# Expert rows gated at the output copy and added to the residual rows by an accumulating scatter

### Which function is being tuned?

```python
def _moe(xn, w_router, b_router, w_gate_up, b_gate_up, w_down, b_down):
    ...
    logits = jnp.dot(xf, w_router, preferred_element_type=jnp.float32) + b_router.astype(jnp.float32)
    top_val, top_idx = lax.top_k(logits, TOP_K)                      # 4 of 32
    gates = jax.nn.softmax(top_val, axis=-1)
    ...
    xs = xf[tok]                                                     # rows sorted by expert
    hgu = lax.ragged_dot(xs, w_gate_up, group_sizes) + b_gate_up[e_sorted]
    gate = jnp.minimum(hgu[:, :D_FF], SWIGLU_LIMIT)
    up = jnp.clip(hgu[:, D_FF:], -SWIGLU_LIMIT, SWIGLU_LIMIT)
    act = (up + 1) * (gate * jax.nn.sigmoid(gate * SWIGLU_ALPHA))
    y = lax.ragged_dot(act, w_down, group_sizes) + b_down[e_sorted]
    y = y * gate_sorted[:, None].astype(y.dtype)
    out = jnp.zeros((t, d), y.dtype).at[tok].add(y)
    return out.reshape(b, s, d).astype(xn.dtype)

def reference(x, norm1_g, w_in, ...):
    ...                                                              # both mixers
    h = h + jnp.einsum('bse,ed->bsd', mixed, w_out[layer])
    hn = _rmsnorm(h, norm2_g[layer])
    h = h + _moe(hn, w_router[layer], b_router[layer], w_gate_up[layer],
                 b_gate_up[layer], w_down[layer], b_down[layer])
    return _rmsnorm(h, normf_g)
```

### Which lines change?

ScalarE's copy of the experts' output now multiplies each row by its gate, and the scatter adds the rows to `hidden` in DRAM instead of writing them to rows of their own. For that, routing stores the gates in DRAM and keeps one number per list entry (token times 4 plus choice); the experts stage gathers the gates of a slot's rows with one indirect DMA per tile, between GpSimd's activation pairs 2 and 3. Rows of a list that no token fills add into rows behind the 2048 of `hidden`. Combine neither loads expert rows nor multiplies by gates.

```diff
# routing
-            nc.gpsimd.iota(blank_i[:], pattern=[[2 * P, COLS]], base=2 * S * TOPK, channel_multiplier=2
+            nc.gpsimd.iota(blank_i[:], pattern=[[2 * P, COLS]], base=2 * S, channel_multiplier=2
...
+            sp.wait_ge(gates_ready, 1)
+            sp.dma_start(scratch["gates"].rearrange("(t p k) o -> p t (k o)", p=P, k=TOPK), gates[:]
+                         ).then_inc(gates_out, 16)
             sp.wait_ge(table_back, 16)
+            sp.wait_ge(gates_out, 16)
...
-            v.tensor_scalar(keep["tokens"][:], mark[:], -1.0, 0.0, ALU.add, ALU.max)
-            v.tensor_scalar(target[:], mark[:], 2.0 * TOPK, -2.0 * TOPK, ALU.mult, ALU.add)
+            v.tensor_scalar(target[:], mark[:], 2.0, -2.0, ALU.mult, ALU.add)
+            v.tensor_scalar(mark[:], mark[:], -1.0, 0.0, ALU.add, ALU.max)
...
-            c.then(v.tensor_tensor(target[:], target[:], picks[:], ALU.add))
+            v.scalar_tensor_tensor(keep["picks"][:], mark[:], float(TOPK), picks[:], ALU.mult, ALU.add)
# experts, GpSimd
                     g.indirect_dma_start(
-                        out=scratch["y"].rearrange("r (h c) -> (r h) c", h=2),
+                        out=scratch["h"].rearrange("r (h c) -> (r h) c", h=2),
                         out_offset=bass.IndirectOffsetOnAxis(ap=dest[:, j, half:half + 1], axis=0),
-                        in_=y[:, j, :], in_offset=None).then_inc(y_out, 16 if j < tiles - 1 else 16 * (ST - tiles + 1))
+                        in_=y[:, j, :], in_offset=None, compute_op=ALU.add).then_inc(y_out, 16 if j < tiles - 1 else 16 * (ST - tiles + 1))
+
+            def shares(s, tiles):
+
+                pool.wait_ge(pick_ready, s + 1)
+                pool.sem_inc(share_go, 1)
+                for j in range(tiles):
+                    g.indirect_dma_start(
+                        out=share[:, j:j + 1], out_offset=None, in_=scratch["gates"],
+                        in_offset=bass.IndirectOffsetOnAxis(ap=pick[:, j:j + 1], axis=0)
+                        ).then_inc(share_in, 16 if j < tiles - 1 else 16 * (ST - tiles + 1))
...
             def rest(s, width):
-                for pair in range(2, 4):
-                    activate(s, width, pair)
+                activate(s, width, 2)
+                shares(s, tile_count(width))
+                activate(s, width, 3)
                 for half in range(2):
                     scatter(s, half, tile_count(width))
# experts, ScalarE
                 act.wait_ge(y_out, OPEN_DMA + 16 * ST * (2 * s + dh))
+                if dh == 0:
+                    act.wait_ge(share_in, 16 * ST * s + 16 * ST)
                 for j in reversed(range(tiles)):
-                    nc.scalar.copy(y[:, j, :], psY[j][:]).then_inc(y_free, ST - tiles + 1 if j == tiles - 1 else 1)
+                    nc.scalar.mul(y[:, j, :], psY[j][:], share[:, j:j + 1]).then_inc(y_free, ST - tiles + 1 if j == tiles - 1 else 1)
# experts, VectorE
-                v.tensor_copy(idx[:], keep["tokens"][:, bass.ds(ST * s, ST)]).then_inc(idx_ready, 1)
+                v.tensor_scalar(idx[:], keep["picks"][:, bass.ds(ST * s, ST)], TOPK_BITS, None, ALU.logical_shift_right
+                                ).then_inc(idx_ready, 1)
...
                         dve.wait_ge(y_out, OPEN_DMA + 32 * ST * s)
+                        dve.wait_ge(share_in, 16 * ST * s)
+                        v.tensor_copy(pick[:], keep["picks"][:, bass.ds(ST * s, ST)]).then_inc(pick_ready, 1)
# combine
-                sp.dma_start(y4[tile.p][:].rearrange("p k d -> p (k d)"), scratch["y"][
-                    bass.ds(tile.t * P * TOPK, P * TOPK), :].rearrange("(p k) d -> p (k d)", k=TOPK)
-                    ).then_inc(y_in[tile.p], 16)
...
                 v.tensor_tensor(acc[p][:, 0:W], psB[0][:], ht[p][:, 0:W], ALU.add).then_inc(sums, 1)
                 v.tensor_tensor(acc[p][:, W:D], psB[1][:], ht[p][:, W:D], ALU.add).then_inc(sums, 1)
-                c.n = 2
-                dve.wait_ge(sums, SUMS * t + 2)
-                dve.wait_ge(y_in[p], 16 * tile.i + 16)
-                for k in range(TOPK):
-                    c.then(v.scalar_tensor_tensor(
-                        acc[p][:], y4[p][:, k, :], keep["gates"][:, bass.ds(t, 1), k:k + 1].rearrange("p a b -> p (a b)"),
-                        acc[p][:], ALU.mult, ALU.add))
-                    if k == 0 and tile.has(-1):
-                        root(tile.at(-1))
+                if tile.has(-1):
+                    root(tile.at(-1))
# scratch in DRAM
-        "h": nc.dram_tensor("hidden", (S, D), F32).ap(),
+        "h": nc.dram_tensor("hidden", (S + COLS * P, D), F32).ap(),
...
-        "y": nc.dram_tensor("expert_rows", (S * TOPK + COLS * P, D), F32).ap(),
+        "gates": nc.dram_tensor("gates_of", (S * TOPK, 1), F32).ap(),
```

More of the change, by code:

```diff
@@ L54 @@
 P_BITS = P.bit_length() - 1
+TOPK_BITS = TOPK.bit_length() - 1
 SPLIT3 = ((0, 0), (0, 1), (1, 0))
@@ L1152, in routing_stage @@
         shifted, power, power_sum = sb("shifted", [P, T, TOPK]), sb("power", [P, T, TOPK]), sb("power_sum", [P, T])
-        power_inv = sb("power_inv", [P, T])
+        power_inv, gates = sb("power_inv", [P, T]), sb("gates", [P, T, TOPK])
         hot = sb("hot", [P, TOPK, T, E])
@@ L1175, in routing_stage @@
         max_ready, exp_ready, picked_ready, ranked = sem("max_ready"), sem("exp_ready"), sem("picked_ready"), sem("ranked")
+        gates_ready, gates_out = sem("gates_ready"), sem("gates_out")
         table_ready, table_out, table_back = sem("table_ready"), sem("table_out"), sem("table_back")
@@ L1321, in _ @@
             c.then(v.reciprocal(power_inv[:], power_sum[:]))
-            c.then(v.tensor_tensor(keep["gates"][:], power[:], power_inv[:].unsqueeze(2).to_broadcast([P, T, TOPK]),
-                                   ALU.mult))
-            c.then(v.tensor_tensor(keep["spread"][:], hot[:, 0], keep["gates"][:, :, 0:1].to_broadcast([P, T, E]),
+            v.tensor_tensor(gates[:], power[:], power_inv[:].unsqueeze(2).to_broadcast([P, T, TOPK]), ALU.mult
+                            ).then_inc(gates_ready, 1)
+            dve.wait_ge(gates_ready, 1)
+            c.then(v.tensor_tensor(keep["spread"][:], hot[:, 0], gates[:, :, 0:1].to_broadcast([P, T, E]),
                                    ALU.mult))
             for k in range(1, TOPK):
-                c.then(v.tensor_tensor(weighted[:], hot[:, k], keep["gates"][:, :, k:k + 1].to_broadcast([P, T, E]),
+                c.then(v.tensor_tensor(weighted[:], hot[:, k], gates[:, :, k:k + 1].to_broadcast([P, T, E]),
                                        ALU.mult))
@@ L1335, in _ @@
             for k in range(1, TOPK):
-                last = v.tensor_scalar(choice[:, k, :], psList[:, k, 0:COLS], 0.0, 2.0 * k, ALU.is_gt, ALU.mult)
+                last = v.tensor_scalar(choice[:, k, :], psList[:, k, 0:COLS], 0.0, float(k), ALU.is_gt, ALU.mult)
             c.then(last)
             v.tensor_scalar(listed[:], mark[:], 0.0, None, ALU.is_gt)
-            v.tensor_scalar(keep["tokens"][:], mark[:], -1.0, 0.0, ALU.add, ALU.max)
-            v.tensor_scalar(target[:], mark[:], 2.0 * TOPK, -2.0 * TOPK, ALU.mult, ALU.add)
+            v.tensor_scalar(target[:], mark[:], 2.0, -2.0, ALU.mult, ALU.add)
+            v.tensor_scalar(mark[:], mark[:], -1.0, 0.0, ALU.add, ALU.max)
             c.then(v.tensor_tensor(picks[:], choice[:, 1, :], choice[:, 2, :], ALU.add))
             c.then(v.tensor_tensor(picks[:], picks[:], choice[:, 3, :], ALU.add))
-            c.then(v.tensor_tensor(target[:], target[:], picks[:], ALU.add))
+            v.scalar_tensor_tensor(keep["picks"][:], mark[:], float(TOPK), picks[:], ALU.mult, ALU.add)
             c.then(v.tensor_tensor(target[:], target[:], blank[:], ALU.subtract))
@@ L1427, in experts_stage @@
         idx, dest = sb("idx", [P, ST], U32), sb("dest", [P, ST, 2], U32)
+        pick, share = sb("pick", [P, ST], U32), sb("share", [P, ST])
         xg = sb("xg", [P, ST, D])
@@ L1450, in experts_stage @@
         y_out = sem("y_out")
-        dest_ready = sem("dest_ready")
-        gather_go, scatter_go, all_stored, fetched = (sem(s) for s in ("gather_go", "scatter_go", "all_stored", "fetched"))
+        dest_ready, pick_ready, share_in = sem("dest_ready"), sem("pick_ready"), sem("share_in")
+        gather_go, share_go, scatter_go, all_stored, fetched = (sem(s) for s in ("gather_go", "share_go", "scatter_go", "all_stored", "fetched"))
         block = ctx.enter_context(nc.Block())
@@ L1834, in combine_stage @@
         sem = stage_semaphores(nc, ctx, "co")
-        y4 = [sb(f"y{p}", [P, TOPK, D]) for p in range(2)]
         ht = [sb(f"h{p}", [P, D]) for p in range(2)]
@@ L1845, in combine_stage @@
         psB = [ps(f"b{n}", [P, W]) for n in range(2)]
-        y_in, h_in, result_out = ([sem(f"{s}{p}") for p in range(2)] for s in ("y_in", "h_in", "result_out"))
+        h_in, result_out = ([sem(f"{s}{p}") for p in range(2)] for s in ("h_in", "result_out"))
```

(7 more changed lines are left out.)

### What did one profiled run look like?

One profiled execution on the slowest core, in us unless ns is written; L12 is line 12 of the kernel. 1 busy time (PEld: TensorE's weight loads), 2 busy tenths in 40 slices (PEclk: granted clock), 3 DMA queues, 4 the chain that ended last, 5 costly groups with the idle time before them and its releaser, 6 DMA issues. The chain is left out here.

```text
span 4406.4 us, 75487 instructions
## 1 busy us (share of the span) xinstructions
PE 3979.7 (90%) x24028; PEld 3523.5 (80%) x24029; DVE 2725.2 (62%) x5057; ACT 1777.5 (40%) x3229; POOL 1424.9 (32%) x1082
## 2 busy tenths in 40 slices
PE   7997989896994899999999999999999999999932
PEld 6875877785783889989888998989989889989810
DVE  7776546545986546656653755766656446556568
ACT  3223335543230434544443544554544334445412
POOL 0000134553442234333332432434334334334212
PEclk9998999965995999999999999999999999999955
DMA  3112111113441445555553645665555435456465
GB/s 116 52 38 84 46 39 58 61 60 125 157 149 54 162 161 193 187 184 188 186 186 119 206 161 196 207 201 173 190 192 200 134 124 180 164 187 202 156 245 223
DMA packets 419002, 655.52 MB, mean 149 GB/s; under 512 B 16465, under 2 KB 283474, under 8 KB 416562
## 3 DMA queue, kind: packets, MB, share of 16 engines
q1 hardware_dynamic: 377778, 528.61, 36.2%
q0 software_dynamic: 24704, 85.21, 4.9%
q10 hardware_dynamic: 16128, 38.15, 2.2%
HBM read 562.91 MB, written 89.00 MB: 148 GB/s over the span
## 5 line engine op out<-in xcount | busy, mean ns | idle before, releaser
L1596 PE MATMUL ex_ps_ring<-ex_xT,ex_wg 128*128 128x256 f32 (+3 forms) x12288 | 1715.6, 301 | 8.2 <-issue 8.2
L1596 PEld LDWEIGHTS ex_ps_ring<-ex_xT,ex_wg 128*128 128x128 f32 x12288 | 1681.9, 188 | 43.2 <-issue 9.0
L1609 PE MATMUL ex_ps_y<-ex_wd,ex_actT 128*128 128x512 f32 x3888 | 949.2, 400 | 33.6 <-issue 15.9
L1609 PEld LDWEIGHTS ex_ps_y<-ex_wd,ex_actT 128*128 128x128 f32 x3888 | 721.0, 189 | 210.3 <-issue 26.4
L1743 DVE TENSOR_TENSOR ex_wg<-ex_raw,ex_wg 128x1024 fp32r<-128x1024 f32 x516 | 710.1, 1376 | 230.5 <-ACT ex_wg L1655 158.4
L1655 ACT CAST ex_wg<-ex_raw 128x1024 fp32r<-128x1024 f32 x384 | 402.7, 1049 | 354.2 <-PE ex_ps_ring L1596 299.1
L1545 POOL TENSOR_TENSOR ex_gate<-ex_gate,ex_sig 128x256 f32<-128x256 f32 (+2 forms) x256 | 356.3, 1393 | 429.5 <-ACT ex_sig L1682 428.9
L1537 POOL DMA_INDIRECT expert_rows<-ex_y,ex_dest x162 | 172.5, 1065 | 955.6 <-ACT ex_y L1694 907.1
L1550 POOL TENSOR_TENSOR ex_up<-ex_gate,ex_up 128x256 f32<-128x256 f32 (+2 forms) x256 | 322.5, 1260 | 383.7 <-DVE ex_up L1775 383.7
L1749 DVE TENSOR_TENSOR ex_wd<-ex_raw,ex_wd 128x1024 fp32r<-128x1024 f32 x256 | 334.2, 1306 | 14.6 <-ACT ex_wd L1670 14.2
L1767 DVE TENSOR_SCALAR ex_gate<-ex_ps_ring,ex_bias 128x256 f32<-128x256 f32 (+2 forms) x256 | 141.5, 553 | 321.9 <-PE ex_ps_ring L1596 321.8
(11 more groups left out here) (257 smaller groups left out, 4584.8 us busy)
## 6 DMA issues: line engine op xcount, KB each, us to landing
ex_raw<-in_w_gate_up SPq DMA_DIRECT2D x258, 1024.0 KB, 5.3
ex_raw<-in_w_down SPq DMA_DIRECT2D x128, 1024.0 KB, 4.9
co_y<-expert_rows SPq DMA_DIRECT2D x16, 2048.0 KB, 8.0
branches<-at_o ACTq DMA_DIRECT2D x48, 264.0 KB, 2.1
mi_rows<-branches SPq DMA_DIRECT2D x16, 792.0 KB, 6.5
at_v<-values SPq DMA_DIRECT2D x48, 256.0 KB, 2.6
ga_x<-in_x SPq DMA_DIRECT2D x16, 512.0 KB, 3.3
ro_x<-in_x SPq DMA_DIRECT2D x16, 512.0 KB, 3.3
```

What stands on the lines that cost most here:

```text
L1596: ins = pe.matmul(ring[i][:, 0:width], wG[i][:, a, k, :], xT[:, b, k, 0:width], start=(m == 0), stop=(m == 3 * KD - 1))
L1609: ins = pe.matmul(psY[j][:], actT[:, a, FU * fp + f, j * P:(j + 1) * P], wD[fp][:, b, f, :], start=(fp == 0 and m == 0), stop=(fp == DUNIT ...
```

### How long did it take before?

| | |
|---|---|
| time, median of 3 runs | 4415.94 us (4397.61 to 4417.22) |
| the profiled execution | 4408.18 us, span 4406.4 us |
| busy, share of the span | TensorE 90%, VectorE 62%, ScalarE 40%, GpSimd 32% |
| experts stage | from about 1540 us to about 4200 us of the span |
| combine stage | from about 4200 us to the end |
| DMA | 655.5 MB, mean 149 GB/s |

### What was predicted before the run?

TensorE paces the experts stage, VectorE combine. From 4415.9 us, combine saves about 78 us and 5 us is charged for the experts stage and routing: about 4343 us, range 4318 to 4385 us.

### What happened to the run time?

The kernel now needs 1.5% less time.

| | before | after |
|---|---|---|
| time, median of 4 runs each | 4409.48 us (4397.61 to 4417.22) | 4336.76 us (4327.42 to 4341.86) |
| ratio | | 0.985 (95% interval 0.9831 to 0.987) |
| the profiled execution, span | 4406.4 us | 4340.1 us |
| up to the first slot's bias copy | 1447.6 us | 1446.2 us |
| experts, first bias copy to last copy of output | 2742.3 us | 2762.7 us |

A forecast was written before the change was run, and what follows sets the result against it.

The forecast's parts named there:

- Combine falls to its next loops, not to nothing: Combine: TensorE's bias products (5.4 us a tile) and loads behind stores (11.4 us for two) bound tiles next, about 5.8 us.
- What combine gives: Combine: a tile takes about 5.8 us instead of 10.9 us, and 15 to 16 tiles save about 78 us.
- What the experts stage takes back: Experts stage: GpSimd's extra gathers, ScalarE's small waits for slower scatters, and routing are charged 5 us together.
- The gathers and the slower scatters are absorbed: Experts stage: gathers' 1.5 us delay fits later idle times; scatters' 3.6 us may double, with about 8 us available.
- The way to a slower kernel: Experts stage: scatters land after some 15 us, ScalarE waits 7 us in 32 slots, costing 110 us: 4448 us; slower 0.04.

### Why the time came out as forecast, and two terms did not

The main cause of the gain is that VectorE's four gated additions left combine. With the additions and the load of expert rows taken out of the kernel before, and nothing else changed, it took 4308.1 us instead of 4403.2 (ratio 0.979), and combine 112 us instead of 202. With only the additions out and the 2 MB load kept, combine took 131 us: taken out first, the additions are worth 71 us, and the load then the other 19.

Point by point:

- **Combine falls to its next loops, not to nothing: right.** The forecast was that the 6.9 us of additions would not come back in full, because TensorE's bias products (3.8 us, then 1.4 us of additions) and the load issued behind a store come next, and that a tile would take about 5.8 us. It took 6.02 us: starts alternate between 5.3 us, where the additions wait for the bias products, and 6.9 us, where they wait for the load. With the store issued one tile later all tiles took 5.2 to 5.4 us.
- **What combine gives: mis-sized.** The forecast took 10.9 us for a tile before and so 78 us. The step that failed was adding up busy times and visible gaps: by the starts of the first and the last tile's additions (4210.5 and 4385.0 us, 15 tiles apart) it was 11.63 us. 15 times 5.6 us are 84 us, and from the last tile's first addition to the end it is another 5.7 (21.4 us before, 15.7 after); combine's own start took 0.3 us longer. Measured: 89.5 us.
- **What the experts stage takes back: mis-sized, and a cause missed.** I charged 5 us for GpSimd's gathers, slower scatters and routing. Measured were 24.6 us, and the largest part was no term of the sum: the change moved the buffers in SBUF. TensorE multiplies in units of 24 products, and a gate or up unit of 256 rows took 2.827 us before and 2.880 us after, 18.5 us over the stage. No wait causes that: with all buffers back at their places, every transfer and gather kept, the units took 2.827 us again. With only xT (the operand that streams through TensorE in these products) and the buffers around it moved up by 192 bytes, the weights left where the change had put them, the units were back as well, and the stage took 2748.2 us instead of 2762.7. So the place of the buffers cost 14 us net; the down products had gained some 3 us by it.
- **A term that was not in the sum: the gated copy.** ScalarE's copy of 128 x 512 from PSUM takes 687 ns with a factor per row and took 592 ns without. TensorE starts the second half of the down products when the first copy of the first half is done. That copy is 0.10 us longer, and it starts 0.08 us later behind the last product (0.67 us after that product's start instead of 0.59 in most slots). The first copies of the second half, which have no added wait for the gates ahead of them, start after 0.59 us in both kernels. So TensorE starts 0.18 us later in each slot, 5.7 us in all. The 0.18 us are there in every run with gated copies, whatever the buffers' place, and in none without. It is the only cost of the gates that was seen to reach TensorE.
- **The end of the experts stage: not foreseen.** From the last copy to combine's first load it takes 18.9 us instead of 14.7. The last to reach the barrier is GpSimd, whose closing DRAIN instruction takes 5.9 us instead of 1.9. The adding does not lengthen it: with a scatter that writes, all else kept, the DRAIN took 9.2 us and the end 22.3 us. Why the DRAIN lasts longer than before is open.
- **The gathers and the slower scatters are absorbed: right.** The scatters land after 5.6 us instead of 3.6 (the forecast said they may double). The trace puts 38.3 us of ScalarE's waiting down to them, in four waits, instead of 10.3 us in one; but ScalarE was waiting for the down products anyway, 437 us for both together after the change and 439 us before. In all 64 halves its first copy started within 1.0 us of the last product's start, as before (1.1 us). TensorE felt nothing of it: with a scatter that writes, the stage has the same length to 1 us.
- **The way to a slower kernel did not come about.** It needed scatters that land after 15 us; the slowest took 9.5.

So the time of 4343 us against a measured 4337 us is in part luck: combine gave 11.5 us more than forecast, the experts stage and its end took 19.6 us more, and the median of before was 6.5 us lower in these runs than in those that the forecast started from. Errors of 11 and 20 us cancelled in part; what is left between 4345 us by this count and 4337 us is of the size by which the earlier stages differ between executions.

The kernel has to keep one order for this change to be sound, and has it: ScalarE overwrites `y` only when the scatters before have landed, so scatters of two slots, which may add to the same rows of `hidden`, are never under way together. The Trainium skill ("DMA: Bandwidth & Descriptors", section "Rules for kernel authors") says why that matters: an accumulate reads its destination and writes it later, and another write that lands in between is lost; one is to wait for the earlier DMA's semaphore. No run here leaves that wait out.

### What carries over to other kernels?

When a bound is taken out, work out the loops behind it before summing the gain, and time the old one by the distance between the starts of the same instruction in the first and last tile, not by adding busy times. After a change that adds or drops a buffer, compare the duration of instructions that the change did not touch: here 192 bytes of unused space in SBUF were worth 14 us more, beside a gain of 73 us. Take the size of such an effect from the stretch that it touches, and look for single waits in it before comparing. Work of another engine that becomes slower (a scatter that adds) may be free where its result is waited for much later; an output copy that TensorE waits for is not.

### What did the runs show of the hardware?

- The rate of back-to-back float32r products of 128 x 128 with weights loaded for each depends on where their operands lie in SBUF. With the moving operand xT 192 bytes lower and the weights 256 bytes lower, a unit of 24 products grew by 0.053 us with 256 or 384 columns and by 0.106 us with 512, and not at all with 320; with the weights 256 bytes lower and xT at its old place it did not grow. Whether xT's own address or its distance from the weights decides is open. The growth is there in the distances of single starts: with 256 columns 117 to 119 ns each before, a repeating 122, 118, 120 ns after. The granted clock was 1.00 in both. The Trainium skill ("SBUF — State Buffer", section "SBUF: two separate sides") says that within the engine side only the port pair shared by VectorE and GpSimd causes contention and that TensorE never waits on anyone. The runs agree so far as other traffic goes, since scatters with or without adding made no difference to the units; but they show that TensorE's products can be slower by the place of an operand alone.
- An accumulating indirect scatter of 128 rows of 2 KB costs GpSimd 1.55 us where a writing one costs 0.96, lands after 5.6 us instead of the 3.6 of the kernel before and makes 64 more packets each ((37664 - 27296) / 162); gathers of one gate per row, 81 of them, landed after 4.3 us, no sooner than the scatters of before.
- In combine without the gated additions, loads and stores of 3 MB a tile kept all DMA engines busy at 427 GB/s.
- GpSimd's DRAIN at the end of the experts stage took 1.94 us in three kernels with scatters that write rows of their own and copies without gates, 5.86 us in four with gates gathered and scatters that add, and 9.21 us in one with gates gathered and scatters that write.
